# The opening of a two-block transformer kernel: the first modulation's sums move from VectorE to TensorE

## The edit

VectorE's eight passes over mod0_w and the ones-products behind them go. Instead TensorE uses each mod0_w tile itself as weights, 32 columns at a time, against the one column of silu(c), and adds up the eight tiles in PSUM: 64 plain float32 products a tile. They start after the last tile of x has been copied. Behind each of the first seven tiles stands one plain float32 product of 128 x 512 (keep_busy) whose result nobody reads, and three behind the eighth. The work of pe_later and norm_spread now lies behind the fifth and the sixth tile. The first two units' split_lo, and the second one's split_hi, move from ahead of the coefficients to between the first rounds of the normalization.

```diff
@@ norm_scale_split
                 norm_scale(dve, key, psum[bank][:, :], m, src, gain)
+                if key == PHASES[0] and m in (1, 2):
+                    split_lo(dve)
@@ norm_round
+                if key == PHASES[0] and m == 1:
+                    split_hi(act)
@@
-        def mod_total(pe, s, j, bank):
-            wait(pe, "mod0_summed", (s, j))
-            for b in range(KT):
-                ins = column_sum(bank, 8 * j + b, mod_acc[:, j * D + b * P:j * D + (b + 1) * P])
-            done(ins, "mod_total", (s, j))
+        def mod_products(pe, t):
+            pe.wait_ge(sg.sem(f"mod0_loaded{t}"), 16)
+            for j, bank in ((1, 3), (0, 6)):
+                for b in range(KT):
+                    c = 8 * j + b
+                    for r in SUM_ROWS:
+                        w = slice(c * P + r.start, c * P + r.stop)
+                        ins = nc.tensor.matmul(psum[bank][r, c:c + 1], mod0_w[:, t, w], cact[:, t:t + 1],
+                                               start=t == 0 and b == 0, stop=t == KT - 1, skip_group_check=True)
+                if t == KT - 1:
+                    done(ins, "mod_total", (0, j))
@@ act_start
-            for _ in range(LOOK):
-                split_hi(act)
+            split_hi(act)
@@ pe_start
-            norm_spread(pe, PHASES[0], 4)
-            pe_later(pe)
-            mod_total(pe, 0, 1, 3)
-            mod_total(pe, 0, 0, 6)
+            wait(pe, "act_c", "c")
+            wait(pe, "x_start", KT - 1)
+            for t in range(KT):
+                mod_products(pe, t)
+                if t < KT - 1:
+                    keep_busy(pe, 1)
+                if t == 4:
+                    pe_later(pe)
+                if t == 5:
+                    norm_spread(pe, PHASES[0], 4)
+            keep_busy(pe, 3)
+
+        def keep_busy(pe, n):
+            for _ in range(n):
+                nc.tensor.matmul(psum[1][:, :], ident[:, :], x[:, 0, :], start=True, stop=True)
@@ dve_start
-            wait(dve, "act_c", "c")
-            acc = mod_acc[:, 0:2 * D]
-            for t in range(KT - 1):
-                dve.wait_ge(sg.sem(f"mod0_loaded{t}"), 16)
-                if t == 0:
-                    ins = nc.vector.tensor_scalar(acc, mod0_w[:, t, :], cact[:, t:t + 1], None, ALU.mult)
-                else:
-                    ins = nc.vector.scalar_tensor_tensor(acc, mod0_w[:, t, :], cact[:, t:t + 1], acc, ALU.mult, ALU.add)
-                vstep(ins)
-                if t == 5:
-                    norm_invert(dve, PHASES[0])
-            t = KT - 1
-            ...
-            for _ in range(LOOK):
-                split_lo(dve)
+            norm_invert(dve, PHASES[0])
             mod_coef(dve, 0, [1], 3)
             mod_coef(dve, 0, [0], 6)
```

## What the kernel has to compute

```python
c_act = jax.nn.silu(c)                                        # (1, 1024)
mod = jnp.split(c_act @ w_ada[l] + b_ada[l], N_MOD, axis=-1)  # w_ada[l]: (1024, 9216)
h = modulate(rms_norm(x, ffn1_norm[l]), mod[0], mod[1])       # h * (1 + scale) + shift
x = x + FFN_RESIDUAL * (1 + mod[2])[:, None, :] * swiglu(h, ffn1_w_gu[l], ffn1_w_down[l])
...
```

## The kernel as it stood

| what | value |
|---|---|
| median of 3 runs (lowest to highest) | 3105.97 us (3105.03 to 3107.11) |
| the profiled execution, its own time | 3104.75 us |
| its span in the profile | 3102.7 us |
| TensorE busy | 3059.0 us, 99% of the span |
| VectorE, ScalarE, GpSimd busy | 58%, 39%, 33% |
| granted TensorE clock, mean of the span | 0.996 |
| first of the 40 slices: TensorE busy, granted clock (tenths) | 6, 8 |
| L299, VectorE split of one weight unit (w_lo), mean | 1223 ns |
| first products of the first pair in the chain: each, at first and from 44.26 us on | 0.43 us, 0.23 us |
| the first pair's first product starts | 39.94 us |

### Profiler output for the unedited kernel

The page is one execution under the profiler, slowest core; times in us unless marked ns, Lnnn a source line. Parts: engine busy times, 40 slices in busy tenths (PEclk is TensorE's granted clock), DMA queues, the critical chain, the costliest instruction groups (busy, mean ns, idle before and its releaser), DMA issues.

```text
span 3102.7 us, 40910 instructions
## 1 busy us (share of the span) xinstructions
PE 3059.0 (99%) x15165; PEld 2477.2 (80%) x15165; DVE 1789.9 (58%) x2456; ACT 1201.9 (39%) x1818; POOL 1021.8 (33%) x722
## 2 busy tenths in 40 slices
PE   6999999999999999999999999999999999999999
PEld 5888877788888888877788888777888887778887
DVE  6454476665446443366665455456776778575443
ACT  4333246432233222246432233465433342443332
POOL 5995000069910830000069820000899100040000
PEclk8999999999999999999999999999999999999999
DMA  7675334267733743332266634222666345343332
GB/s 253 205 209 150 94 92 124 75 192 209 207 101 117 209 122 97 94 92 74 75 183 204 205 118 131 75 62 73 205 205 200 106 129 108 98 144 98 98 92 95
DMA packets 581136, 420.53 MB, mean 136 GB/s; under 512 B 41718, under 2 KB 541253, under 8 KB 579865
## 3 DMA queue, kind: packets, MB, share of 16 engines
q1 hardware_dynamic: 542116, 287.93, 31.7%
q0 software_dynamic: 35456, 124.01, 13.6%
q10 hardware_dynamic: 3444, 7.02, 0.8%
HBM read 413.10 MB, written 8.68 MB: 136 GB/s over the span
## 4 chain that ended last, share of the span: by engine, by line
PE 94%; DVE 3%; ACT 1%; DMA 1%; issue 0%; SPq 0%; DVEq 0%; ACTq 0%
PE bank L327 29%; PE bank L329 28%; PE bank L328 28%; PE bank L1579 1%; PE bank L1608 1%; PE bank L1635 1%; DMA raw<-in_ffn_w_gu 1%; PE bank L363 1%; PE bank L365 1%; PE bank L364 1%; DVE tmp L465 1%; DVE w_lo L308 1%; PE bank L1592 0%; DVE h_lo L475 0%; DVE w_lo L299 0%
## 5 line engine op out<-in xcount | busy, mean ns | idle before, releaser
L327 PE MATMUL bank<-h_hi,w_hi 128*128 128x512 f32 x2624 | 1036.0, 395 | 7.8 <-DVE h_lo L475 4.7
L329 PE MATMUL bank<-h_hi,w_lo 128*128 128x512 f32 x2624 | 1022.9, 390 | 0.0
L328 PE MATMUL bank<-h_lo,w_hi 128*128 128x512 f32 x2624 | 1022.7, 390 | 0.0
L308 DVE TENSOR_TENSOR w_lo<-raw,w_hi 128x1024 fp32r<-128x1024 f32 x414 | 598.0, 1444 | 590.0 <-ACT w_hi L291 588.3
L291 ACT ACTIVATE w_hi<-raw 128x1024 fp32r<-128x1024 f32 x414 | 437.9, 1058 | 786.0 <-PE bank L329 786.0
L327 PEld LDWEIGHTS bank<-h_hi,w_hi 128*128 128x128 f32 x2624 | 491.8, 187 | 127.2 <-issue 15.4
L329 PEld LDWEIGHTS bank<-h_hi,w_lo 128*128 128x128 f32 x2624 | 491.7, 187 | 105.6
L328 PEld LDWEIGHTS bank<-h_lo,w_hi 128*128 128x128 f32 x2624 | 492.1, 188 | 99.6 <-issue 0.5
L766 POOL TENSOR_TENSOR mod_acc<-mod_acc,mod_w 128x1024 f32<-128x1024 f32 x168 | 441.9, 2631 | 14.7
L327 PE MATMUL bank<-hid_hi,w_hi 128*128 128x512 f32 (+1 forms) x1068 | 414.9, 388 | 0.4
L329 PE MATMUL bank<-hid_hi,w_lo 128*128 128x512 f32 (+1 forms) x1068 | 413.1, 387 | 0.0
(11 more groups left out here) (433 smaller groups left out, 3195.9 us busy)
## 6 DMA issues: line engine op xcount, KB each, us to landing
raw<-in_ffn_w_gu SPq DMA_DIRECT2D x176, 512.0 KB, 4.4
mod_w<-in_w_ada POOLq DMA_DIRECT2D x128, 512.0 KB, 4.0
mod_w<-in_mod_w POOLq DMA_DIRECT2D x96, 512.0 KB, 4.2
raw<-in_ffn_w_in SPq DMA_DIRECT2D x88, 512.0 KB, 3.8
raw<-in_ffn_w_down SPq DMA_DIRECT2D x64, 512.0 KB, 3.9
raw<-in_w_in SPq DMA_DIRECT2D x34, 512.0 KB, 3.7
raw<-in_ffn_w_out SPq DMA_DIRECT2D x32, 512.0 KB, 3.9
raw<-in_ffn_w_down SPq DMA_DIRECT2D x32, 384.0 KB, 3.3
```

Of the source, the lines that this page charges most:

```text
L308: loop(nc.vector.tensor_tensor(w_lo[:, u % 2, :], raw[:, u % 2, :], w_hi[:, u % 2, :].bitcast(F32), ALU.subtract), "split_lo", times)
L327: nc.tensor.matmul(dst, a_hi, b_hi, start=start, stop=False)
L328: nc.tensor.matmul(dst, a_hi, b_lo, start=False, stop=False)
L329: return nc.tensor.matmul(dst, a_lo, b_hi, start=False, stop=stop)
```

## Measured

Change in run time: +0.68%.

| | before | after |
|---|---|---|
| median, us | 3106.04 (3105.03 to 3107.11) | 3127.22 (3124.94 to 3128.38) |
| ratio to before | | 1.0068, 95% interval 1.0056 to 1.0080 |
| span of the profiled execution, us | 3102.7 | 3126.6 |
| mean granted TensorE clock | 0.996 | 0.993 |
| coefficients ready (first L465), us | 37.51 | 59.09 |

The kernel is 21.2 us slower by the medians and 23.9 us by the two profiled spans. 21.6 us of it stand there when the first h tile can be made, 23.2 when the third weight unit begins. After that TensorE is busy 99% of the span in both, and nothing is given back.

The account below looks back on a forecast made before the run. TensorE was taken to bound the kernel from the first pair on. Coefficients 2.0 us later, two splits +2.4 and faster first products about -1.6 summed to +2.8 us: 3108 us, range 3102 to 3122.

Parts of the forecast that it names:

- the sums take 17.5 us at full clock and end at 39.1: Sums on TensorE: 8 x 1.06 + 7 x 0.95 + about 2.4 us; coefficients at 39.5, 2.0 us later than before.
- the clock would mostly hold: TensorE during the sums: 1.3 us idle and about half the work dense, so full clock mostly stays; the step in doubt.
- TensorE could start the sums at 21.5 us: Start of the sums: TensorE may begin at 21.5 us, when ScalarE has copied the last of x.
- The price of 8.3 ns for a short matmul at full clock: Short matmuls in the sums: about 8.3 ns each at full clock, 1.06 us for a tile of 128.
- the best case of the prediction: Sums end just after the last load, some 3.5 us ahead; no gain over 0.2% in reach, faster 0.04.
- The way to slower that it named: Clock falls during the sums: 31.6 us, sums at 53, kernel 17 us later at 3123 us; slower overall had 0.38.
- two of VectorE's splits of the first weight units: First rounds: two splits of 1.22 us each add 2.4 us; first nine products at 0.23 instead of 0.43 save about 1.6.
- the rest of the kernel, bound by TensorE, keeps the shift whole: From the first pair to the end: TensorE bounds the kernel, so whatever moves the first pair moves the end.

Follow-up runs that it names:

- gaps filled, one unread: Changed kernel plus unread dense products where TensorE idled between the turns of x (one behind tiles 3 and 5, two behind 7); 3128.54 us, 1.0074.
- gaps filled, three unread: Against "gaps filled, one unread": three unread dense products instead of one behind each of the first seven tiles; 3127.54 us, ratio 1.0071.
- the run with 128 columns and filled gaps: Against "gaps filled, one unread": sums in products of 128 columns instead of 32; 3159.88 us, ratio 1.0175.

## Looking back

### Why the prediction was wrong

**The main cause.** The sums became one serial chain on TensorE, from 21.6 to 58.6 us, that goes slower than the loads it was to follow. It costs 21.6 us by the time when the coefficients are ready (37.5 before, 59.1 after); the kernel's medians differ by 21.2. Before, VectorE took 2.35 us for a tile and kept up with the loads. After, a tile takes 3.82 us, and it is 6.20 us from the end of the first hole to the end of the second. One of VectorE's passes before, which waited 0.30 us for its tile to land:

```profile
21.71 2.35 DVE L909 SCALAR_TENSOR_TENSOR mod_acc<-mod_w,cact,mod_acc 128x2048 f32<-128x2048 f32 x1 [0.30 <-DMA mod_w<-in_w_ada]
```

The prediction had the sums take 17.5 us at full clock and end at 39.1. They took 37.0 and ended at 58.6. It failed at two steps: that the clock would mostly hold (at half clock the work took 32.9 us, 15.4 more than forecast), and the supply of instructions, a term that it did not have (4.0 us of holes). Two limits lie close together there, so that lifting one alone frees little:

- The work at half clock: 1.82 us of short products and 2.00 of an unread one.
- The supply of TensorE's instructions: 64 products of a tile are 128 matmuls and 128 weight loads, and with every 128 pairs the trace shows a transfer of 16 KB on the instruction queue. The time from one end of a hole to the next:

| kernel | clock | loads beside | us |
|---|---|---|---|
| changed | 0.50 | yes | 6.20 |
| no unread products | 0.50 | yes | 5.66 |
| gaps filled, one unread | 0.50 | yes | 5.65 |
| gaps filled, three unread | 1.00 | yes | 5.65 |
| no unread products | 0.50 | no | 3.72, 4.01 and 3.45 |
| held back behind the loads | 1.00 | no | 3.45 |

Without loads the shortest is 3.45 us at either clock. Beside them it is 5.65 in three kernels that differ in clock and in the work between; why it is 6.20 in the changed kernel stays open. So the pace hangs on the loads and, as far as these rows go, not on the clock. In the first four kernels of this table the first hole in the sums comes behind the 222nd matmul of the span, whatever stands before it. Here 33 are the turns of x and the row vectors, 128 and what follows are the short products, and 2, 6 and 8 are unread ones: 33 + 128 + 2 + 59 in the changed kernel, 33 + 189 without unread products, and with filled gaps 33 + 8 + 128 + 2 + 51 and 33 + 8 + 128 + 6 + 47.

With the seven unread products taken out (14 us of work) the kernel took 3123.1 us, only 4.1 less: the rest turned into holes. With the clock held at 1.00 by filled gaps and three unread products a tile it took 3127.5, no less at all. With products of 128 columns, a quarter of the instructions, no hole was left, though a tile then took 6.7 us. With the sums held back until the weights had landed, holes came back at full clock with no load near. An estimate from these rows for what I had forecast, one unread product a tile and a clock that holds: the second hole ends at 34.2 us, five more blocks of 128 pairs follow at 3.45 us each at best and then a part of one, about 1 us of work, and the sums end at 52 to 53 instead of 39. At half clock without any hole they would end at 54.6, by subtraction. So each of the two alone would have missed the forecast by over 13 us. Neither kernel was run.

The Trainium skill, "Runtime: NRT & Kernel Launch", section "Instruction fetch mechanics", says that instructions are refilled in blocks of 16 KiB, 256 of them, over a DMA queue that the sequencer drives. The trace agrees: packets of 16 KB, once in 128 pairs. It also says that this fetch is hidden by the issue of instructions. Here it wasn't: up to 4.1 us of idle at one block, and where they differ the measurement decides.

**Point by point.**

- That TensorE could start the sums at 21.5 us, when ScalarE has copied the last of x: right, 21.6.
- That the clock would mostly hold, with 1.3 us of idle time and about half the work dense: wrong, and the step that moved the sum most within what was priced. It fell in 21 to 22 us, behind the idle stretch from 20.2 to 21.6 and in the turns with gaps before it, and was 0.50 until 62 to 63 us, with TensorE fully busy from 34.4 on. I had reasoned from a fall at 23.65 us, after 3.4 us of idle time, in the old trace that so short a gap would not do it. That reading was off: 0.65 for 23 to 24 us is 1.00 until 23.3 and 0.50 from there, 3.1 us after the last turn of x ended. And a fall 1.6 us after the last turn in the changed kernel, with TensorE at work again, shows that the length of one gap was the wrong thing to read. Half the work being dense did not hold it either: with the sums held back behind the loads the clock rose at 54.8 us and fell at 61.6, with one unread product a tile and 0.31 us of idle time between. The kernel before already had the sign of it: at 0.50 all through 31 to 33 us while busy with small products. The Trainium skill, "TensorE: Matmul & The Clock Gate", section on the HAM clock gate, puts it that "the default state is throttled, and activity releases the throttle"; the trace agrees in part. The kernel with three unread dense products a tile and filled gaps held 1.00 where the changed one was at 0.50; but the granted clock also reads 1.00 over the first 12 us of the span, in which TensorE did nothing.
- The price of 8.3 ns for a short matmul at full clock: 9.2 measured (1.18 us for 128), when three unread products a tile held the clock. 0.12 us a tile too little.
- A term that was missing: the supply of instructions, 4.0 us of holes in the changed kernel and about 14 with the unread products between the tiles taken out. It also undoes the best case of the prediction, sums that end just after the last load: at 5.65 us a block beside the loads that was out of reach.
- The way to slower that it named, a clock that falls, the sums at 53 us and the kernel at 3123, was nearly what came. Its missing parts are the 4.0 us of holes and some 1.3 in the prices at half clock (15.0 + 14.0 + 3.9 instead of 31.6). It was given too small a chance, and 3122 was too low an upper bound because it ended just below that path.
- That two of VectorE's splits of the first weight units, put among the rounds that make h, would cost more than the full clock gives back (+2.4 - 1.6 us): right in kind, small in size. From the coefficients to the third unit's first product it was 15.9 us before and 17.4 after, +1.6 instead of +0.8. ScalarE's split of the third unit starts at 74.14 us and waits no longer for TensorE, to be done with the first unit, but for VectorE, which comes to the last h_lo at 71.5 and to band_rows at 73.1 in the chain of waits, behind the two splits put among the rounds.
- That the rest of the kernel, bound by TensorE, keeps the shift whole: right, 23.2 us at the third unit, 23.9 at the end.

### What to carry to other kernels

When work moves onto TensorE, count its instructions, not only the time of its matmuls. In these runs 128 pairs of weight load and matmul with one moving column took 1.2 us at full clock and 1.8 at half. But from the first hole on, behind 222 matmuls, 128 pairs came at best every 3.45 us, and every 5.65 while bulk loads filled the DMA queues. An idle stretch called "issue" in the middle of a tile, at equal distances counted in instructions, beside packets on the instruction queue, is the mark of it. Price work at both clock levels when it stands in an opening with gaps, and take the slow price as the likeliest unless a row shows such a mix of work at full clock.

### What the runs showed that I had not expected

- With the gaps filled and one unread product a tile, the clock went from 1.00 to 0.50 within a hole of 3.50 us, 1.8 us after it opened. Two holes of 1.78 and 1.59 us, with three unread products a tile, left it at 1.00. What made it fall isn't shown: it fell in two other kernels with next to no idle time.
- The supply sets the pace also without any load beside it: with the sums held back, 3.45 us for 2.4 us of work at full clock; without unread products, 3.45 us for 1.9 us of work at half.
- Pairs of a weight load of 32 columns and its matmul come every 14 ns at half clock (1.82 us for 128); with 128 columns a pair takes 209 (6.68 us for 32). For the same weights that is 4 x 14 = 57 ns against 209, 3.7 times faster in quarters. That fewer and wider products would leave no holes was true, and the kernel took 26.5 us more by it: 3149.6 against 3123.1 us, both without unread products between the tiles.
- TensorE's clock fell at about 25 us in the run with 128 columns and filled gaps, with no idle time before it.
